# Keys normalised once and transposed by pairs of tiles, with a new order of events and the search step split into three

### Which function is being tuned?

```python
h = rms_norm(x, norm_g[l])
proj = h @ w_in[l]
...
kv_a = (rms_norm(c_kv, kv_norm_a[l]) @ w_kv_up_a[l]).reshape(B, L, 2 * N_KV_A, HEAD_DIM)
k_a = rms_norm(k_a, k_norm_a[l])
k_c = rms_norm(compress(k_cmp.reshape(kv_shape), cmp_pos_k[l], w_cmp_k1[l], w_cmp_k2[l]), k_norm_cmp[l])
k_s = rms_norm(k_slc.reshape(kv_shape), k_norm_slc[l])
k_w = rms_norm(k_win.reshape(kv_shape), k_norm_win[l])
...
dots = jnp.einsum('bqhd,bsd->bqhs', qi, k_idx).astype(jnp.float32) * IDX_SCALE
score = jnp.einsum('bqh,bqhs->bqs', wi, jax.nn.relu(dots))
_, sel = lax.top_k(score, k_top)
```

### Which lines change?

Each head of the keys stands in `nat` once, so that a tile has 128 columns, two tiles share one turn of a transpose bank (`tr.ks.0` to `tr.ks.3`), and ScalarE and VectorE each write one head per instruction. The compressed keys are treated alike. `nat` has 6 buffers. A search step is three events (`bit`, `drop`, `trial`), and the wait for it stands ahead of the next step. ORDER, LOADS and ATTENTION are new lists; the parts of ORDER from the last projection of the indexer to the middle of the search are shown. In the rest of it, the low parts of QI1, QB0 and QA0 are VectorE's and that of Z0 is GpSimd's, and the high parts of QI1 and KS are VectorE's; in ATTENTION the high part of O0 is VectorE's and that of O1 ScalarE's.

```diff
 ORDER = """
...
-norm.sm.6 kc.0 norm.sm.7 tr.sm.6 tr.qi.0 tr.sm.7 rest.kc.0 low.pool.KC.1 low.pool.KC.2 score.0 score.1 score.2
-high.act.KS score.3 kc.1 low.dve.KS.0 score.4 low.dve.KS.1 score.5 kc.2 out.kc.0 out.kc.1 rt.sm.7 high.act.QB0
-low.pool.KC.3 low.pool.QB0.0 score.6 score.7 low.pool.QB0.1 search low.pool.QB0.2 kc.3 out.kc.2 qb.0 bit.30
-low.pool.QB0.3 bit.29 out.kc.3 rt.up.0 ks.0 up.0 rt.up.1 bit.28 high.act.QB1 bit.27 ks.1 low.dve.QB1.0 norm.ks.0
-high.act.QA0 cmp bit.26 low.pool.QA0.0 norm.up.0 bit.25 up.1 low.dve.QB1.1 bit.24 tr.ks.0 add bit.23 low.pool.QA0.1
-low.pool.QA0.2 rt.up.2 bit.22 tr.up.0 up.2 low.pool.QA0.3 bit.21 norm.ks.1 bit.20 norm.up.1 ks.2 norm.ks.2 gate.0
-cmpout qb.1 rows.qb.0 bit.19 rt.up.3 bit.18 rt.up.4 high.dve.QA1 norm.up.2 qa.0 up.3 low.dve.QA1.0 tr.up.1 ks.3
...
+norm.sm.7 tr.sm.6 tr.qi.1 kc.0 tr.sm.7 rest.kc.0 sigmoid high.dve.KS score.0 score.1 out.kc.0 pos low.pool.KC.3
+score.2 low.dve.KS.0 score.3 kc.1 score.4 score.5 score.6 out.kc.1 score.7 high.act.QB0 out.kc.2 search bit.30 drop.30
+trial.30 low.dve.KS.1 low.dve.QB0.0 low.dve.QB0.1 out.kc.3 kc.2 kc.3 bit.29 drop.29 trial.29 rt.sm.7 qb.0 ks.0 bit.28
+drop.28 trial.28 up.0 norm.ks.0 norm.up.0 bit.27 drop.27 trial.27 high.act.QB1 cmp bit.26 drop.26 trial.26 bit.25
+drop.25 trial.25 bit.24 drop.24 trial.24 ks.1 up.1 low.dve.QB1.0 high.act.QA0 norm.ks.1 low.dve.QB1.1 qb.1 rt.up.0
+low.dve.QA0.0 bit.23 drop.23 trial.23 norm.up.1 low.dve.QA0.1 add bit.22 drop.22 trial.22 up.2 bit.21 drop.21 trial.21
+rt.up.1 ks.2 rt.up.2 rows.qb.0 norm.ks.2 bit.20 drop.20 trial.20 bit.19 drop.19 trial.19 high.dve.QA1 norm.up.2 qa.0
+low.dve.QA1.0 bit.18 drop.18 trial.18 low.dve.QA1.1 up.3 cmpout rt.up.3 high.dve.Z0 gate.0 tr.ks.0 low.pool.Z0.0
+rt.up.4 ks.3 bit.17 drop.17 trial.17 tr.up.0 norm.ks.3 low.pool.Z0.1 norm.up.3 low.pool.Z0.2 up.4 bit.16 drop.16
+trial.16 ks.4 bit.15 drop.15 trial.15 norm.ks.4 low.pool.Z0.3 qa.1 tr.ks.1 norm.up.4 tr.qb.0 rt.up.5 ks.5 tr.up.1 up.5
...
 """
...
@@ -318,15 +321,15 @@
         causal, ties_to, x_res = o_causal[:, :], o_causal[:, :], o_xres[:, :]
         selmask = sb("selmask", [P, L], BF16)
 
-        N_NAT = 4
+        N_NAT = 6
         nat = sb("nat", [P, N_NAT, 2 * P])
         pick = sb("row_picker", [P, NR * P // 2])[:, :].bitcast(BF16).rearrange("p (r h j) -> p r h j", r=NR, h=HG)
         o_small = sb("small_sb", [P, N_SMALL])
         wup, gain, rows, seen, bgate = (o_small[:, SMALL[n]] for n in ("wup", "gain", "rows", "seen", "bgate"))
         eye = sb("eye", [P, P])[:, :]
         ones = sb("ones", [1, P])
-        o_kc = sb("kc_nat", [HD, NG, 2, HD])
-        kc = o_kc[0:N_C, :, :, :]
+        o_kc = sb("kc_nat", [HD, NG, HD])
+        kc = o_kc[0:N_C, :, :]
         vc = sb("vc", [N_C, NG, HD])
         kcT = sb("kcT", [P, NG, HD])
         junk = sb("junk", [P, 2, P], BF16)
@@ -597,11 +600,18 @@
 
             return [hq[:, part] if n == XQ_AT else h_tile(n - (n > XQ_AT), part) for part in range(2)]
 
+        def pair_of(n):
+
+            return [(n[0], 2 * n[1] + b) for b in range(2)]
+
+        def tr_of(norm):
+            return turn_of["tr", norm if norm[0] == "sm" else (norm[0], norm[1] // 2)]
+
         def key_dst(unit):
             kind, t = unit
             if kind == "kc":
                 return kcT[:, :, :]
-            return {"ks": ksT, "kw": kwT, "up": kaT}[kind][:, :, t * P:(t + 1) * P]
+            return {"ks": ksT, "kw": kwT, "up": kaT}[kind][:, :, 2 * t * P:2 * (t + 1) * P]
 
         block = ctx.enter_context(nc.Block())
 
@@ -715,7 +725,7 @@
                 pool.wait_ge(s_wlo_pool, POOL_PIECES * LOW_POOL.index(c) + piece + 1)
 
             link(nc.gpsimd.memset(minus_half[:, :], -0.5))
-            nc.gpsimd.memset(o_kc[:, :, :, :], 0.0).then_inc(s_ncst, 1)
+            nc.gpsimd.memset(o_kc[:, :, :], 0.0).then_inc(s_ncst, 1)
             pool.wait_ge(s_ncst, 1)
             for what, n in order:
                 if what == "root_x":
@@ -742,8 +752,7 @@
                     pool.wait_ge(s_ta, act_read((what, n)))
                     link(root(ssq_c[0:N_C, :], HD))
                     r = ssq_c[0:N_C, :].unsqueeze(2).to_broadcast([N_C, NG, HD])
-                    link(nc.gpsimd.tensor_tensor(kc[:, :, 0, :], kc[:, :, 0, :], r, ALU.mult))
-                    nc.gpsimd.tensor_tensor(kc[:, :, 1, :], kc[:, :, 1, :], r, ALU.mult).then_inc(s_kcn, 1)
+                    nc.gpsimd.tensor_tensor(kc, kc, r, ALU.mult).then_inc(s_kcn, 1)
                     pool.wait_ge(s_kcn, 1)
                 elif what == "q_rows":
 
@@ -794,7 +803,7 @@
 
             def free_nat(n):
                 if n >= N_NAT:
-                    act.wait_ge(s_tp, turn_of["tr", norms[n - N_NAT]] + 1)
+                    act.wait_ge(s_tp, tr_of(norms[n - N_NAT]) + 1)
 
             def unit_out(u):
                 kind, a = units[u]
@@ -850,8 +859,7 @@
                 else:
                     free_nat(n)
                     for g in range(NG):
-                        last = nc.scalar.activation(nat[:, n % N_NAT, g * P:(g + 1) * P].rearrange("p (two d) -> p two d", two=2),
-                                                    bank[:, g * HD:(g + 1) * HD].unsqueeze(1).to_broadcast([P, 2, HD]),
+                        last = nc.scalar.activation(nat[:, n % N_NAT, g * HD:(g + 1) * HD], bank[:, g * HD:(g + 1) * HD],
                                                     ACT.Copy, scale=ssq[:, n % N_NAT, g:g + 1])
                 last.then_inc(s_ue, 1)
 
@@ -891,10 +899,11 @@
                     last = nc.scalar.activation(zT[:, a, :, :], bank.rearrange("p (h t) -> p h t", h=HG), ACT.Copy)
                 else:
                     dst = key_dst(unit)
-                    w = dst.shape[2]
-                    src = bank.rearrange("p (m t) -> p m t", m=4)[:, 0:2, 0:w]
-                    g = {"kc": G_KC, "ks": G_KS, "kw": G_KW, "up": G_KA}[kind]
-                    last = nc.scalar.activation(dst.bitcast(F32R), src, ACT.Copy, scale=gain[:, g:g + 1])
+                    col = {"kc": G_KC, "ks": G_KS, "kw": G_KW, "up": G_KA}[kind]
+                    for g in range(NG):
+                        own = slice(g * HD, (g + 1) * HD)
+                        last = nc.scalar.activation(dst[own, g, :].bitcast(F32R), bank[own, 0:dst.shape[2]], ACT.Copy,
+                                                    scale=gain[own, col:col + 1])
                 last.then_inc(s_ta, 1)
 
             def score_out(h):
@@ -929,8 +938,7 @@
                 src = turn_bank(k)[0:N_C, :]
                 for g in range(NG):
                     squares(src[:, g * HD:(g + 1) * HD], ssq_c[0:N_C, g:g + 1])
-                for two in range(2):
-                    nc.scalar.activation(kc[:, :, two, :], src[:, 0:P].rearrange("p (g d) -> p g d", g=NG), ACT.Copy)
+                nc.scalar.activation(kc, src[:, 0:P].rearrange("p (g d) -> p g d", g=NG), ACT.Copy)
                 nc.scalar.activation(vc[:, :, :], src[:, P:2 * P].rearrange("p (g d) -> p g d", g=NG), ACT.Copy)\
                   .then_inc(s_ta, 1)
 
@@ -1049,11 +1057,13 @@
                     last = nc.vector.tensor_tensor(lo.bitcast(F32R), bank.rearrange("p (h t) -> p h t", h=HG), hi,
                                                    ALU.subtract)
                 elif unit in key_trs:
-                    g = {"kc": G_KC, "ks": G_KS, "kw": G_KW, "up": G_KA}[kind]
-                    keys = key_dst(unit)[HD:P]
-                    src = bank[HD:P, :].rearrange("p (m t) -> p m t", m=4)[:, 0:2, 0:keys.shape[2]]
-                    last = nc.vector.scalar_tensor_tensor(out=keys.bitcast(F32R), in0=src, scalar=gain[HD:P, g:g + 1],
-                                                          in1=keys, op0=ALU.mult, op1=ALU.subtract)
+                    dst = key_dst(unit)
+                    col = {"kc": G_KC, "ks": G_KS, "kw": G_KW, "up": G_KA}[kind]
+                    for g in range(NG):
+                        own, other = slice(g * HD, (g + 1) * HD), slice((1 - g) * HD, (2 - g) * HD)
+                        last = nc.vector.scalar_tensor_tensor(
+                            out=dst[other, g, :].bitcast(F32R), in0=bank[own, 0:dst.shape[2]], scalar=gain[own, col:col + 1],
+                            in1=dst[own, g, :], op0=ALU.mult, op1=ALU.subtract)
                 else:
                     g = G_QA if kind == "qa" else G_QB
                     for h in range(HG):
@@ -1063,8 +1073,15 @@
                             scalar=gain[:, g:g + 1], in1=hi, op0=ALU.mult, op1=ALU.subtract)
                 last.then_inc(s_td, 1)
 
-            def count(op, at, into, start=None):
-                link(nc.vector.tensor_scalar(selmask[:, :], score, at, start, op, ALU.add, accum_out=into))
+            def no_wait(ins):
+
+                chain[0] += 1
+                ins.then_inc(s_dv, 1)
+
+            search_at = [0]
+
+            def count(op, at, into, start=None, then=link):
```

(86 more changed lines are left out.)

### What does the profiler show before the change?

One profiled execution on the slowest core, in us unless ns is written; L12 is line 12 of the kernel. 1 busy time (PEld: TensorE's weight loads), 2 busy tenths in 40 slices (PEclk: granted clock), 3 DMA queues, 4 the chain that ended last, 5 costly groups with the idle time before them and its releaser, 6 DMA issues.

```text
span 254.4 us, 5188 instructions; the slowest of 8 cores (250.0 to 254.4 us)
## 1 busy us (share of the span) xinstructions
PE 237.6 (93%) x1850; PEld 211.7 (83%) x1852; DVE 193.2 (76%) x397; ACT 160.1 (63%) x488; POOL 131.8 (52%) x161
## 2 busy tenths in 40 slices
PE   8999999999999997999899899998696898989995
PEld 3799999997888996999899799998484686658975
DVE  0378975724755979993999999999989889797442
ACT  2576993565587277674599489755886648557110
POOL 0338378390007311983438477664098998974100
PEclk9999999999999999799999999999989999999999
DMA  6999531333000690026053820499920002400002
GB/s 207 266 335 346 196 100 66 133 95 106 4 0 0 219 274 5 3 76 254 10 180 147 243 91 3 78 215 216 359 103 1 0 3 77 171 4 4 0 0 85
DMA packets 16556, 29.72 MB, mean 117 GB/s; under 512 B 1169, under 2 KB 13329, under 8 KB 15506
## 3 DMA queue, kind: packets, MB, share of 16 engines
q1 hardware_dynamic: 16528, 29.38, 37.8%
q10 hardware_dynamic: 2, 0.00, 0.0%
HBM read 28.86 MB, written 0.52 MB: 115 GB/s over the span
## 4 chain that ended last, share of the span: by engine, by line
PE 51%; DVE 32%; DMA 7%; issue 6%; ACT 3%; DVEq 0%; ACTq 0%
PE ps L1300 15%; DVE selmask L1067 10%; PE ps L1296 9%; DMA w_raw<-in_w_chunks 7%; PE ps L1380 4%; DVE w_low L1025 4%; PE ps L1470 4%; PE ps L1259 3%; PE ps L1420 3%; PE ps L1482 3%; PE ps L1340 3%; PE ps L1455 2%; PE ps L1427 2%; DVE topk_state L1088 1%; PE ps L1386 1%
## 5 line engine op out<-in xcount | busy, mean ns | idle before, releaser
L714 POOL TENSOR_TENSOR w_low<-w_raw,w_high 128x512 fp32r<-128x512 f32 x36 | 51.0, 1417 | 26.6 <-ACT w_high L793 20.4
L1300 PE MATMUL ps<-w_high,ht_parts 128*128 128x256 f32 (+1 forms) x384 | 51.9, 289 | 0.0
L1300 PEld LDWEIGHTS ps<-w_high,ht_parts 128*128 128x128 f32 x384 | 48.1, 196 | 0.3
L1067 DVE TENSOR_SCALAR_CACHE_REDUCE selmask<-score,topk_state 128x1024 bf16<-128x1024 f32 x33 | 44.0, 1333 | 0.9
L780 ACT ACTIVATE junk<-ps 128x64 bf16<-128x64 f32 (+2 forms) x74 | 17.0, 249 | 20.2 <-PE ps L1300 20.0
L683 POOL TENSOR_SCALAR ssq<-ssq 128x1 f32<-128x1 f32 (+2 forms) x24 | 8.3, 347 | 39.6 <-ACT va L814 22.1
L1300 PE MATMUL ps<-w_low,ht_parts 128*128 128x256 f32 (+1 forms) x192 | 26.7, 282 | 1.2 <-DVE w_low L1025 1.2
L793 ACT ACTIVATE w_high<-w_raw 128x2048 fp32r<-128x2048 f32 (+1 forms) x12 | 22.9, 1912 | 6.2 <-DMA w_raw<-in_w_chunks 6.2
L1300 PEld LDWEIGHTS ps<-w_low,ht_parts 128*128 128x128 f32 x192 | 24.6, 194 | 1.4 <-DVE w_low L1025 1.4
L1013 DVE SCALAR_TENSOR_TENSOR x_in<-x_in,cmp_buffers,g_bcast 128x1024 f32<-128x1024 f32 x9 | 13.0, 1447 | 14.9 <-POOL cmp_buffers L684 14.7
L684 POOL TENSOR_TENSOR ssq<-ssq,minus_half 128x1 f32<-128x1 f32 (+2 forms) x24 | 20.9, 869 | 2.5
(11 more groups left out here) (196 smaller groups left out, 541.9 us busy)
## 6 DMA issues: line engine op xcount, KB each, us to landing
w_raw<-in_w_chunks SPq DMA_DIRECT2D x16, 1024.0 KB, 8.1
x_in<-in_x SPq DMA_DIRECT2D x8, 512.0 KB, 12.1
attention<-in_lines SPq DMA_DIRECT2D x8, 256.0 KB, 7.6
w<-in_w_cmp SPq DMA_DIRECT2D x1, 1024.0 KB, 6.0
wo_raw<-in_w_chunks SPq DMA_DIRECT2D x1, 1024.0 KB, 5.5
w_raw<-in_w_narrow SPq DMA_DIRECT2D x1, 896.0 KB, 9.9
attention<-in_lines SPq DMA_DIRECT2D x4, 192.0 KB, 7.2
x_in<-in_xq SPq DMA_DIRECT2D x1, 512.0 KB, 11.9
```

The costliest lines, as they stand in the source:

```text
L714: nc.gpsimd.tensor_tensor(lo.bitcast(F32R), raw, hi, ALU.subtract).then_inc(s_wlo_pool, 1)
L1067: link(nc.vector.tensor_scalar(selmask[:, :], score, at, start, op, ALU.add, accum_out=into))
L1300: last = mm(bank[:, 0:w.shape[1]], h.bitcast(F32R), w, start=begin, stop=end)
```

### How fast was the old version?

| | |
|---|---|
| median of 3 runs | 255.32 us (255.0 to 256.02) |
| the profiled execution | 256.31 us, span of its slowest core 254.4 us |
| spans of the 8 cores | 250.0 to 254.4 us |
| granted TensorE clock | 0.986 to 0.999 of full speed |
| PE busy | 237.6 us (93%) |
| DVE busy | 193.2 us (76%) |
| ACT busy | 160.1 us (63%) |
| POOL busy | 131.8 us (52%) |
| chain that ended last | PE 51%, DVE 32%, DMA 7%, issue 6%, ACT 3% |

### What happened to the run time?

The edit saved 1.3% of the run time.

| | before | after |
|---|---|---|
| median | 255.2 us (255.0 to 256.02) | 251.89 us (251.84 to 252.08) |
| spans of the 8 cores in the profile | 250.0 to 254.4 us | 247.2 to 250.1 us |
| first selection count starts, middle core / last core | 175.3 / 178.4 us | 174.8 / 175.0 us |

The ratio is 0.9866, 95% interval 0.9843 to 0.9888: 3.3 us faster. The "first selection count" is the first VectorE count behind the search. It stands where the projections end and marks the border between the two lists, so the document follows it.

A forecast was written before the change was run, and what follows sets the result against it. TensorE and VectorE, both nearly full up to the attention, were taken as the bound. VectorE's 3.5 + 3.9 - 3.7 + 1 = 4.7 us, near TensorE's 5.1, gave 255.3 - 4.7 = 250.6 us, range 246.5 to 255.5.

The forecast's parts named there:

- 25 transposes go, worth 5.1 us: Up to the attention on TensorE: 24 key transposes and one of compressed keys go, at 0.41 us a pair, 5.1 us.
- so a gain must shorten both: Up to the attention: TensorE and VectorE are both nearly full, so the time falls only if both get shorter.
- banks are released less often: On TensorE up to the attention: banks and turns are released less often; no size given.
- VectorE's sum: VectorE's terms up to the attention: 3.5 + 3.9 - 3.7 + 1 = 4.7 us, about TensorE's 5.1 us.
- the search starts 3.5 us earlier: VectorE before the search: product kc.2, about 5.4 us between scores 5 and 6, moves behind all scores; 3.5 us gained.
- the 3.92 us wait for QA1 goes: VectorE's idle time for weight chunk QA1 goes, as its slot is freed earlier; 3.92 us gained.
- three more pieces cost 3.7 us: VectorE behind the start of the search: three more low pieces, net, at 1.22 us each, 3.7 us lost.
- search waits give 1 us: VectorE in the search: waits behind each of 31 steps are covered by other work, perhaps 1 us gained.
- The attention takes the same 76 us: The attention, some 76 us: its small exchanges among engines are taken as worth nothing.
- The way to the other side: VectorE's high parts delay scores, three pieces stay, no idle time returns, saved transposes stay hidden: 259 us; slower at 0.09.

### Why was the prediction right, and where its steps failed?

The forecast was 250.6 us (246.5 to 255.5, faster at 0.82), and 251.89 us was measured, 3.3 us below the 255.2 before. Time and direction held; the account behind them did so only in part.

**The main cause.** On the slowest core VectorE's first count of the selection, the border between projections and attention, starts 3.4 us earlier (178.4 us before, 175.0 after), and what follows it takes 0.9 us less (76.0 and 75.1 us). What is gone from the slowest core is a wait of VectorE for the weight chunk QA1, 3.92 us before. The traces lead it back to TensorE. Before, TensorE stood 1.80 us waiting for a copy by ScalarE in the compression of the keys; its granted clock then fell to 0.55, 16 products took 3.60 us instead of the 2.27 us on a core without the fall, and so the slot for QA1 came free, and its transfer was issued, 3.45 us later than on that core. In the new order other products stand where TensorE waited, no core has this wait or this fall, and the transfer is issued 8.5 us earlier. This chain is read from the traces of three kernels, on all their cores, and was not tried by an edit of its own.

The gain needs both halves of the change. With the new layout (and the split search step) under the old lists the kernel took 255.98 us and had the wait for QA1 again; with the old layout under the new lists it took 255.92 us, without that wait but with another stall; with both it took 251.89 us. That other stall is the transpose banks', and what the layout gives is not fewer transposes but fewer turns of these banks: two tiles share one of four. With two turns for each pair and all other writes as in the new kernel, it took 257.14 us (one execution), and TensorE stood still for 5.0 us waiting for VectorE to empty a bank. Doubling the same transposes inside one bank took 251.92 us, no time at all. ScalarE's wider writes alone delayed the selection by about 0.5 us. A worth of about 1 us is the attention list's. The lists' single moves in the projections, and the split search step, were not tried one by one, so how their part divides stays open.

**TensorE: 25 transposes go, worth 5.1 us.** This is the step that failed. It multiplied a count by a price and took an engine that is busy nearly all the time for a bound ("so a gain must shorten both"). Adding 24 transposes back cost nothing measurable, so TensorE has slack where they stand. The price was too high as well: 0.41 us is how long a pair lasts, while in the kernel with two turns for each pair they start 0.22 us apart back to back, which makes 25 transposes 2.8 us. The prediction did say that banks are released less often, and gave that no price; it was nearly the layout's whole worth, 4 us under the new lists. That the wrong term came out near VectorE's sum made the sum look confirmed when it was not.

**VectorE: the search starts 3.5 us earlier.** Right: on the middle core 78.1 us instead of 82.2, 4.1 us. But the work and the waits added behind it use this up: the earliest of the first selection counts moved the other way, from 173.6 to 173.9 us.

**VectorE: the 3.92 us wait for QA1 goes.** Right that it goes, on every core, and right that the chunk's slot is freed earlier: its transfer was issued at 110.08 us on the slowest core before and at 101.60 after. But it was read from the slowest core. Five of eight cores had no such wait before, and the middle core's first selection count moved by 0.5 us only, from 175.3 to 174.8 us. What changed is the last core, 178.4 to 175.0 us, and the metric is that of the last core. With the old lists and the new layout the wait was there again, 4.35 us on one core, and the counts were 5.5 us apart. The prediction took the late transfer as it was; that a fall of TensorE's clock made it late on two of the eight cores was not seen.

**VectorE: three more pieces cost 3.7 us, search waits give 1 us.** The pieces are there, at 1.2 us each. The search waits gave less: a search step behind another takes 1.82 us as before; where a weight piece follows, it starts 0.13 us behind the trial value's start instead of 0.25, but that is so in five places, 0.6 us. The step missed one term: VectorE waits for ScalarE's high parts of weights, 1.3 us behind QA1. Its stretch from QA1 to the selection grew from 59.9 to 62.4 us; beside those waits, one search step and three key writes more stand in it, and two weight pieces fewer.

**The attention takes the same 76 us.** Wrong. With the old attention list the new kernel took 252.88 us, 1.0 us more. With the new list, cores end about 73.1 us after the first selection count, and those whose TensorE clock stayed low longer in that stretch 75.1 us. So about 2 us are lost again on the slowest cores, and it is they that set the time.

**The way to the other side.** The slower case (259 us) had the high parts of QI1 and KS delay the scores. They did not: the search started earlier on every core.

**What was luck.** The sum moved the border by 4.7 us and the attention by nothing; the runs moved the border by 3.4 us on the last core and by 0.5 us on the middle one, and the attention by 0.9 us. The miss of 1.3 us is as small as it is only because the attention made up for part of the shortfall, which the prediction did not foresee.

### What carries over to other kernels?

When engines work through fixed lists and share a small ring of banks, count the turns of the ring and ask which engine empties it late, before counting instructions; the price of a turn is the stall of everything queued behind it. A busy share of 93% does not make an engine the bound here: repeat the removed work in place, and if that costs nothing, its removal was worth nothing. Read a wait on several cores before it is put into a sum, since the slowest core's wait is worth only its distance to the next slowest; and ask what issued a late transfer late, as it may be a wait of another engine some 10 us before.

### What did the runs show of the hardware?

Idle time of TensorE cost twice here, once as the wait and once as clock. With two turns for each pair TensorE was busy for 14.96 of the 20 us up to 140 us; the granted clock was 0.93 there and 0.81 in the next 10 us, in which the 16 products behind the 2.8 us gap took 3.78 us instead of about 2.1. In the kernel before, on its slowest core, a 1.80 us wait up to 99.5 us was followed by a clock of 0.88 from 99 to 102 us and 0.55 from 102 to 105. The same happens in the new kernel where the projections end: on one core, after a stretch with 0.91 of 3 us busy, the clock was 0.58 and 0.50 in the next two, that is at or near 1.2 GHz, though TensorE was busy for 2.44 and 3.00 us of them. The Trainium skill, "TensorE: Matmul & The Clock Gate", section "A second HAM failure mode: psum-queue depth-cycling", describes a kernel whose short idle times between groups, made by cycling through PSUM banks, let the clock change between two levels again and again. The traces here agree as far as a stall goes, with 0.81 behind the ring's stalls and 1.00 in the same stretch without them; each fall here follows one stretch of waits and does not repeat with each group.

Whether a core has the short dip or the long one differs between cores with the same program and nearly the same times: with the transposes doubled in their bank, one core had a mean clock of 0.980 and took 75.1 us from the selection to its end, another 0.992 and 73.2 us. What decides it was not tried.
